# A mixture-of-experts encoder: 64 slots for the last wide expert, a new order of its last units, and halves at the opening and the close

### Which function is being tuned?

```python
def swiglu(x, wg, wu, wd):
    return (jax.nn.silu(x @ wg) * (x @ wu)) @ wd

def moe_swiglu(x, w_router, b_router, wg, wu, wd):
    logits = (x @ w_router).astype(jnp.float32) + b_router.astype(jnp.float32)
    top_v, top_i = lax.top_k(logits, TOP_K)
    top_w = jax.nn.softmax(top_v, axis=-1)
    combine = jnp.sum(jax.nn.one_hot(top_i, N_EXPERTS, dtype=jnp.float32) * top_w[..., None], axis=-2)
    out = jnp.zeros_like(x)
    for e in range(N_EXPERTS):
        out = out + combine[..., e:e + 1] * swiglu(x, wg[e], wu[e], wd[e])
    return out

for l in range(DEPTH):
    h = layer_norm(ALPHA * x + hybrid_mixer(x, ...), ln1_g[l], ln1_b[l])
    f = swiglu(h, ...) if l % 2 == 0 else moe_swiglu(h, ...)
    x = layer_norm(ALPHA * h + f, ln2_g[l], ln2_b[l])
```

### Which lines change?

- The last pair's wide item gets 64 slots in place of 96: two groups of 32 slots, not three. Its slots are written twice side by side, so that a scatter of either half of the columns reads its own 64 rows.
- In the second column block of the last pair, the wide item's downs come ahead of the narrow item's last gate unit, and the wide hidden values are turned one unit earlier.
- The sums of the tail that need the tokens and the wide item (four each) are put behind the second and third unit of the narrow ups; before, they stood around the last of those ups and the first narrow down.
- The very last unit comes by two transfers of 1 MB, and TensorE waits for the second only at its second half.
- At the start the second weight unit is loaded, rounded and subtracted in two halves, and the first parts of x are issued from the two queues in another way.

```diff
--- before.py
+++ after.py
@@ -52,7 +52,7 @@
 
 
 FULL, NARROW, SIDE = 128, 64, 32
-ITEM_CAP = [96, NARROW, 96, NARROW, FULL, NARROW, 96, NARROW]
+ITEM_CAP = [96, NARROW, 96, NARROW, FULL, NARROW, NARROW, NARROW]
 ITEM_RANK = [0, 4, 2, 5, 1, 6, 3, 7]
 SECOND = (0, 2)
 CANDIDATES = E + len(SECOND)
@@ -100,7 +100,8 @@
 
     g, d = range(GATE_UNITS), range(DOWN_UNITS[b])
     if (p, b) == (PAIRS - 1, EXP_BLOCKS - 1):
-        return [("A", "g", g), ("B", "g", g[:1]), ("A", "u", g), ("B", "g", g[1:]), ("A", "d", d), ("B", "u", g), ("B", "d", d)]
+        return [("A", "g", g), ("B", "g", g[:1]), ("A", "u", g), ("B", "g", g[1:3]), ("A", "d", d), ("B", "g", g[3:]), ("B", "u", g),
+                ("B", "d", d)]
     return [("A", "g", g), ("B", "g", g), ("A", "u", g), ("B", "u", g), ("A", "d", d), ("B", "d", d)]
 
 
@@ -115,7 +116,7 @@
 
 def turned_a_after(p, b):
 
-    return ("B", "g", 2) if (p, b) == (PAIRS - 1, EXP_BLOCKS - 1) else ("B", "u", 0)
+    return ("B", "g", 1) if (p, b) == (PAIRS - 1, EXP_BLOCKS - 1) else ("B", "u", 0)
 
 
 def turned_b_after(p, b):
@@ -449,7 +450,8 @@
         landed = [sem(f"landed{n}") for n in range(RAW)]
         fetched = [sem(f"fetched{n}") for n in range(RING)]
         x_in = [[sem(f"x_in{t}_{n}") for n in range(2)] for t in range(TT)]
-        first_in = [sem(f"first_in{n}") for n in range(3)]
+        first_in = [sem(f"first_in{n}") for n in range(4)]
+        last_in = sem("last_in")
         tokens_in, consts_in, par_in, gatew_in, poolw_in, ln_in, out_done = map(sem, (
             "tokens_in", "consts_in", "par_in", "gatew_in", "poolw_in", "ln_in", "out_done"))
 
@@ -657,12 +659,14 @@
                 sp.dma_start(xf[:, t, 4 * n:4 * n + 4, :].rearrange("p k c -> p (k c)"), x_cols[t, n]) \
                     .then_inc(x_in[t][n], 16)
 
+            load_x(0, 0)
             for n in range(4):
                 c = slice(n * FBLK, (n + 1) * FBLK)
                 sp.dma_start(raw_of(0)[:, c], front[0, :, c]).then_inc(first_in[n] if n < 3 else landed[0], 16)
-            load_x(0, 1)
             load_x(1, 1)
-            load(1)
+            for n in range(2):
+                c = slice(n * 2 * FBLK, (n + 1) * 2 * FBLK)
+                sp.dma_start(raw_of(1)[:, c], front[1, :, c]).then_inc(landed[1] if n else first_in[3], 16)
             load(2)
             sp.dma_start(side[:, 0:GATE_W], gates_d).then_inc(gatew_in, 16)
             load(3)
@@ -673,6 +677,11 @@
             sp.dma_start(tokens[:].rearrange("p t d -> p (t d)"), x_rows).then_inc(tokens_in, 16)
             for n in range(RAW, FRONT_UNITS):
                 load(n)
+
+            def fetch_last(s, src, landed_at):
+                for n in range(2):
+                    c = slice(n * EUNIT // 2, (n + 1) * EUNIT // 2)
+                    sp.dma_start(ring[s][:, c], src[:, c]).then_inc(last_in if n else landed_at[0], 16)
 
             def fetch(s, kind, b, src, landed_at):
                 sp.dma_start(ring[s][:, 0:width_of(kind, b)], src).then_inc(landed_at[0], 16)
@@ -703,7 +712,10 @@
                     ring_free(SLOT[n])
                 else:
                     sp.wait_ge(unit_done, done(BEFORE[n]))
-                fetch(SLOT[n], kind, b, expert_source(kind, b, q, experts[p, stream]), landing(n))
+                if n < N_UNITS - 1:
+                    fetch(SLOT[n], kind, b, expert_source(kind, b, q, experts[p, stream]), landing(n))
+                else:
+                    fetch_last(SLOT[n], expert_source(kind, b, q, experts[p, stream]), landing(n))
 
             sp.wait_ge(table_ready, 1)
             n_over = sp.value_load(order_int[0:1, MAX_ITEMS + 2:MAX_ITEMS + 3], min_val=0, max_val=MAX_OVER)
@@ -832,13 +844,18 @@
                     act.wait_ge(unit_done, n - HIGH + 1)
                 if n == 0:
                     a.copy(w_hi[:, 0, 3 * FBLK:], raw_of(0)[:, 3 * FBLK:]).then_inc(hi_ready, 1)
+                elif n == 1:
+                    a.copy(w_hi[:, 1, 2 * FBLK:], raw_of(1)[:, 2 * FBLK:]).then_inc(hi_ready, 1)
                 else:
                     a.copy(w_hi[:, n % HIGH, :], raw_of(n)).then_inc(hi_ready, 1)
 
             def round_first(n):
                 act.wait_ge(first_in[n], 16)
-                c = slice(n * FBLK, (n + 1) * FBLK)
-                a.copy(w_hi[:, 0, c], raw_of(0)[:, c]).then_inc(hi_first, 1)
+                if n < 3:
+                    c = slice(n * FBLK, (n + 1) * FBLK)
+                    a.copy(w_hi[:, 0, c], raw_of(0)[:, c]).then_inc(hi_first, 1)
+                else:
+                    a.copy(w_hi[:, 1, 0:2 * FBLK], raw_of(1)[:, 0:2 * FBLK]).then_inc(hi_first, 1)
 
             def ahead():
 
@@ -1020,8 +1037,8 @@
                 norm_std(3, 1)
                 ahead()
 
-            for t in range(TT):
-                act.dma_start(xf[:, t, 0:4, :].rearrange("p k c -> p (k c)"), x_cols[t, 0]).then_inc(x_in[t][0], 16)
+            for t, n in ((1, 0), (0, 1)):
+                act.dma_start(xf[:, t, 4 * n:4 * n + 4, :].rearrange("p k c -> p (k c)"), x_cols[t, n]).then_inc(x_in[t][n], 16)
             x_high(0, 0, 0)
             round_first(0)
             x_high(0, 1, 0)
@@ -1030,6 +1047,7 @@
             ahead()
             x_high(0, 0, 1)
             x_high(0, 1, 1)
+            round_first(3)
             ahead()
             ahead()
             for l in range(LAYERS):
@@ -1199,6 +1217,10 @@
                                     w_hi[:, 0, 3 * FBLK:].bitcast(F32), ALU.subtract).then_inc(lo_ready, 1)
                     return
                 dve.wait_ge(hi_ready, n + 1)
+                if n == 1:
+                    v.tensor_tensor(w_lo[:, 1, 2 * FBLK:], raw_of(1)[:, 2 * FBLK:],
+                                    w_hi[:, 1, 2 * FBLK:].bitcast(F32), ALU.subtract).then_inc(lo_ready, 1)
+                    return
                 if n >= SPLIT:
                     dve.wait_ge(unit_done, n - SPLIT + 1)
                 v.tensor_tensor(w_lo[:, n % SPLIT, :], raw_of(n), w_hi[:, n % HIGH, :].bitcast(F32),
@@ -1206,8 +1228,11 @@
 
             def subtract_first(n):
                 dve.wait_ge(hi_first, n + 1)
-                c = slice(n * FBLK, (n + 1) * FBLK)
-                v.tensor_tensor(w_lo[:, 0, c], raw_of(0)[:, c], w_hi[:, 0, c].bitcast(F32), ALU.subtract) \
+                if n < 3:
+                    u, c = 0, slice(n * FBLK, (n + 1) * FBLK)
+                else:
+                    u, c = 1, slice(0, 2 * FBLK)
+                v.tensor_tensor(w_lo[:, u, c], raw_of(u)[:, c], w_hi[:, u, c].bitcast(F32), ALU.subtract) \
                     .then_inc(lo_first, 1)
 
             def ahead():
@@ -1471,6 +1496,7 @@
             ahead()
             x_low_half(0, 0, 1)
             x_low_half(0, 1, 1)
+            subtract_first(3)
             ahead()
             for l in range(LAYERS):
                 mixer(l)
@@ -1571,7 +1597,12 @@
                         .then_inc(pick_b, 1)
 
             def wide_slots(p, slot_of, combine_of):
+                twice = iota[:, 0:NARROW].unsqueeze(1).to_broadcast([P, 2, NARROW])
                 for t in range(TT):
+                    if p < PAIRS and CAP_A[p] == NARROW:
+                        v.tensor_scalar(slots_of(p)[:, 0, t, :].rearrange("p (a c) -> p a c", a=2), twice, slot_of(t),
+                                        combine_of(t), ALU.is_equal, ALU.mult).then_inc(pickc_ready, 1)
+                        continue
                     v.tensor_scalar(slots_of(p)[:, 0, t, :], iota, slot_of(t), combine_of(t), ALU.is_equal, ALU.mult) \
                         .then_inc(pickc_ready, 1)
 
@@ -1710,7 +1741,8 @@
                 dve.wait_ge(ysa_ready, p + 1)
                 for g in range(BANKS_A[p]):
                     for j in range(4):
-                        ins = v.tensor_copy(y_a[g * SIDE:(g + 1) * SIDE, j * (D // 4):(j + 1) * (D // 4)],
+                        row = g * SIDE + (NARROW * (j // 2) if CAP_A[p] == NARROW else 0)
+                        ins = v.tensor_copy(y_a[row:row + SIDE, j * (D // 4):(j + 1) * (D // 4)],
                                             y_q[j * SIDE:(j + 1) * SIDE, g, :])
                 ins.then_inc(ya_placed, 1)
 
@@ -1900,11 +1932,15 @@
                 def values(t, halves_):
                     for half in halves_:
                         n = mixer_unit(l, "v", half)
-                        if t == 0 and n:
+                        if t == 0 and n > 1:
                             arrived(n)
                         tile_arrived(2 * l, t, half)
                         w = parts_of(n, FBLK)
                         for kk in range(4):
+                            if t == 0 and n == 1 and kk == 0:
+                                pe.wait_ge(lo_first, 4)
+                            elif t == 0 and n == 1 and kk == 2:
+                                arrived(n)
                             last = product(bank[t][:, :], x_parts(4 * half + kk, slice(t * P, (t + 1) * P)),
```

(21 more changed lines are left out.)

### Where does the old version spend its time?

How to read it: one execution, slowest core, us unless ns; L and a number is a source line. 1 busy time by engine, 2 the same in 40 slices (tenths; PEclk the granted TensorE clock), 3 DMA queues, 4 the chain that set the end, 5 groups by cost and what they waited for, 6 DMA issues and landing times.

```text
span 1236.5 us, 20520 instructions
## 1 busy us (share of the span) xinstructions
PE 1211.2 (98%) x9113; PEld 735.9 (60%) x9113; DVE 457.0 (37%) x668; ACT 346.1 (28%) x432; POOL 83.4 (7%) x108
## 2 busy tenths in 40 slices
PE   8999999999999999999999999999999999999996
PEld 7997888887998533444433534565567762344442
DVE  5988644447886401000100000164664631010013
ACT  5575444335562010000000000054454530000001
POOL 0652000000470000000000000000000000000000
PEclk8999999999999999999999999999999999999998
DMA  9736545553437999999999999999999999999993
GB/s 371 285 143 236 208 174 201 176 199 116 157 146 283 363 385 427 418 426 427 427 427 427 424 425 427 426 427 429 427 425 425 428 426 427 428 426 424 427 422 134
DMA packets 38843, 426.60 MB, mean 345 GB/s; under 512 B 4320, under 2 KB 4448, under 8 KB 7392
## 3 DMA queue, kind: packets, MB, share of 16 engines
q1 hardware_dynamic: 37440, 421.06, 82.6%
q0 software_dynamic: 1024, 3.67, 0.9%
q10 hardware_dynamic: 288, 0.52, 0.1%
HBM read 424.19 MB, written 1.05 MB: 344 GB/s over the span
## 4 chain that ended last, share of the span: by engine, by line
PE 89%; DVE 5%; DMA 3%; ACT 1%; issue 1%; SPq 0%; DVEq 0%; ACTq 0%
PE bank L2234 18%; PE bank L2263 15%; PE bank L1830 11%; PE bank L1832 11%; PE bank L1831 11%; PE bank L2255 8%; PE bank L2225 8%; DMA ring<-in_wgu 2%; PE bank L2142 2%; DVE w_lo L1204 2%; PE bank L2165 1%; PE bank L2270 1%; ACT w_hi L836 1%; DMA ring<-in_front 1%; PE bank L2170 1%
## 5 line engine op out<-in xcount | busy, mean ns | idle before, releaser
L2234 PE MATMUL bank<-ring,arena 128*32 128x512 f32 (+1 forms) x2304 | 220.0, 540 | 0.7 <-issue 0.7
L2263 PE MATMUL bank<-ring,arena 128*64 128x384 f32 (+1 forms) x1024 | 198.2, 542 | 0.5 <-DMA ring<-in_wgu 0.5
L1678 DVE TENSOR_TENSOR arena<-arena,bank 128x1536 f32<-128x1536 f32 (+4 forms) x16 | 22.1, 1379 | 427.3 <-PE bank L2234 349.9
L2234 PEld LDWEIGHTS bank<-ring,arena 128*32 128x32 f32 x2304 | 74.1, 110 | 144.0 <-issue 143.9
L1204 DVE TENSOR_TENSOR w_lo<-ring,w_hi 128x2048 fp32r<-128x2048 f32 x60 | 138.7, 2318 | 50.9 <-PE bank L1832 45.5
L2263 PEld LDWEIGHTS bank<-ring,arena 128*64 128x64 f32 x1024 | 71.2, 137 | 120.0 <-issue 118.6
L836 ACT CAST w_hi<-ring 128x2048 fp32r<-128x2048 f32 x60 | 114.0, 1910 | 72.8 <-PE bank L1832 65.3
L1705 DVE TENSOR_TENSOR ring_fast<-ring,ring_fast 128x1024 fp32r<-128x1024 f32 (+1 forms) x92 | 102.5, 1131 | 61.2 <-ACT ring_fast L1096 58.1
L2225 PE MATMUL bank<-ring,arena 128*32 128x256 f32 x2016 | 112.1, 380 | 0.0
L1096 ACT CAST ring_fast<-ring 128x1024 fp32r<-128x1024 f32 (+1 forms) x92 | 88.1, 976 | 45.4 <-PE bank L1832 32.6
L2255 PE MATMUL bank<-ring,arena 128*64 128x512 f32 x448 | 99.4, 596 | 0.0
(11 more groups left out here) (263 smaller groups left out, 1372.9 us busy)
## 6 DMA issues: line engine op xcount, KB each, us to landing
ring<-in_wgu SPq DMA_DIRECT2D x64, 2048.0 KB, 24.5
ring<-in_wd_exp SPq DMA_DIRECT2D x56, 2048.0 KB, 23.2
ring<-in_wgu SPq DMA_DIRECT2D x64, 1536.0 KB, 18.3
ring<-in_front SPq DMA_DIRECT2D x60, 1024.0 KB, 4.9
arena<-in_ln POOLq DMA_DIRECT2D x6, 512.0 KB, 4.9
ring<-in_front SPq DMA_DIRECT2D x4, 256.0 KB, 5.3
tokens<-in_x_rows SPq DMA_DIRECT2D x1, 1024.0 KB, 22.9
ring<-in_ln SPq DMA_DIRECT2D x2, 512.0 KB, 4.5
```

Source lines behind the costliest of these rows:

```text
L2234: last = mm(bank[WORK_A + g][j * SIDE:(j + 1) * SIDE, 0:QUARTER[b]], left, w[:, c0:c0 + QUARTER[b]], start=k == 0, stop=k == DK - 1)
L2263: last = mm(bank[(GATE_B if kind == "g" else UP_B) + m][h * NARROW:(h + 1) * NARROW, 0:QUARTER[b]], xg_n[:, k, :], w[:, c0:c0 + QUARTER[b] ...
```

### What were the times without the change?

| | |
|---|---|
| time, median of 3 runs | 1238.41 us (1235.43 to 1239.78) |
| the profiled execution: time, span | 1238.36 us, 1236.5 us |
| TensorE (PE) busy | 1211.2 us, 98% of the span |
| VectorE (DVE), ScalarE (ACT) busy | 457.0 us, 346.1 us |
| chain of waits by engine | PE 89%, DVE 5%, DMA 3% |
| DMA rate from about 464 us to 1206 us | 421 to 432 GB/s |
| granted TensorE clock, mean | 0.992 of full |

### What was expected?

The prediction took the kernel to be bound by transfers where the change acts most, with DMA full at 426 GB/s from 464 us. It summed 1238.4 - 5.5 (end) - 4.5 (opening) = 1228.4 us, range 1223.5 to 1233.5 us.

### Faster or slower?

Run time went up by 16.3%.

| | before | changed |
|---|---|---|
| time, median | 1239.1 us (1235.43 to 1240.7, 4 runs) | 1439.82 us (1439.05 to 1442.71, 4 runs) |
| ratio, 95% interval | | 1.1629 (1.1598 to 1.1661) |
| span of the profiled execution | 1236.5 us | 1437.2 us |
| TensorE busy | 1211.2 us | 1358.8 us |
| read from HBM | 424.19 MB | 468.23 MB |

What follows compares the result with a forecast made beforehand.

Steps and rivals of the forecast that it cites:

- the improbable case: Last pair's wide item: the fourth-largest expert holds over 64 tokens, so an extra item runs; about 1332 us, slower 0.07.
- The price of the extra item: Extra item for tokens over the slots: 44 MB at 426 GB/s adds 103 us, for about 1332 us.
- The end: Last pair: TensorE ready at each landing, last product near 1217.2 us in place of 1222.7 us, 5.5 us earlier.
- The opening: Kernel start: second unit's first half comes in time; 2.5 us less standing still, 2.9 us from the clock, counted as 4.5 us.
- The rival of the clock: Last pair: many short waits bring the clock to 0.50, last downs take twice as long; near 1234 us, no separate chance.

### Why was the prediction wrong: the improbable case was the real one?

**The main cause.** The forecast of 1228.4 us rests on the last pair's wide expert, the fourth-largest, having at most 64 tokens; all that could make the kernel slower was given a chance of 0.07. That step failed. The expert has 65 to 96 tokens: kernels that flag it above 64 run an extra item, kernels that flag it above 96 do not. The extra item, one more pass over that expert's weights for the tokens beyond its slots, costs the 200 us. Left out of the changed kernel, the time is 1235.52 us, ratio to the kernel before 0.9988 (0.9978 to 0.9997); forced on the kernel before, with nothing of the change in it, it gives 1434.47 us; with one number of the changed kernel set back to 96 slots the time is 1238.74 us. A profile shows how long slots take and not how many are filled; 96 slots without an extra item tell only that the count is at most 96. What was missing was the count itself, which the given inputs settle. The prediction said that no row shows the counts, and bet on them.

**The price of the extra item was half of the real one.** The prediction named this case and gave it 103 us: 44 MB at 426 GB/s. It took 197 us (forced on the kernel before) to 204 us (changed kernel with and without it, 1439.82 - 1235.52; the two were measured apart, and the kernel before had medians of 1239.1 and 1237.47 us beside them). The step that failed was the limit: the main stage is bound by transfers, and the same was taken for the extra item. But an item of 128 slots in plain float32 is bound by TensorE. In the changed kernel four units of the extra item's gates take 27.75 us, 6.94 us each, against 4.9 us for a transfer of 2 MB at 426 GB/s. With half of the extra item's product columns left out of the changed kernel the time fell by 63.0 us, which no transfer-bound item would do. In spans, the changed kernel with the extra item is 204.6 us longer than without it:

| from the end of the last narrow down, changed kernel with the extra item | us |
|---|---|
| until the first weights are there (1219.05 to 1227.61) | 8.6 |
| products (six pieces of the chain) | 149.9 |
| between them: activations, hidden values, turns, copies | 16.3 |
| scatter of the extra item and the adds (1393.8 to 1404.5) | 10.7 |
| tail sums, made a second time, at a granted clock of 0.50 (1404.5 to 1427.4) | 23.0 |
| last norm and the stores | 9.8 |
| same stretch without the extra item (1218.8 to 1232.6) | -13.8 |
| sum | 204.5 |

The first weights are fetched only after the last main unit is used up, though the transfers had ended about 6 us earlier, and no second stream works while the extra item's values are made: the two streams of a pair hide that time from each other, an item alone does not. The tail sums are made twice in this path, and the clock adds to them: with the extra item forced on the kernel before, the same number of sums took 13.6 us, as the granted clock came back to 1.00.

The Trainium skill's page "TensorE: Matmul & The Clock Gate", section "Why this matters for your kernels", says that matmuls with few output rows run at the same time when each has its own group of columns of the array. The trace agrees: 192 matmul records of 32 slots (four units of an item with 96 slots) take 15.69 us, 82 ns each, while 64 records of 128 slots and the same 384 columns take 20.92 us, 327 ns each. The time goes by slots, so 128 slots cost four groups of 32. The extra item holds only the 1 to 32 tokens beyond 64, which one group of 32 slots would have taken; by these rows its products would then be about a quarter of 149.9 us, some 37 us, and the transfers of 103 us would be the limit. That is an estimate and was not tried.

**The gain without the extra item was forecast at 10 us and is 2.0 us** (1237.47 to 1235.52 us). So with 64 tokens or fewer the kernel would have taken about 1235.5 us, 7 us more than forecast. Two terms were too large.

- *The end: 5.5 us forecast.* The step was that TensorE stands ready at each landing, so that only half a unit runs after the last one. Right was that 64 slots turn into waits for weights: from 1080 to 1140 us TensorE was busy 46.41 us of 60 us in the changed kernel, at the same 426 GB/s. But those waits end with the second of the last four ups. With the extra item left out, from 1191.55 us on TensorE had 3.70 + 1.99 us of tail sums ahead of the last two ups, 2.0 us of standing still for the last hidden values and their copy, and 10.52 us of downs, and ended at 1218.8 us, nearly 6 us after the last weights (about 1213 us). Before, token sums of 2.84 us ran while the last hidden values were made, and two more sums while they were copied, so that TensorE did not stand still there. With 96 slots and all else of the change the kernel is no faster than before, 1.0014 (1.0004 to 1.0025); the 64 slots give 3.2 us. Counted from the start of the expert stage, the last down ended after 808.9 and 809.1 us in the two traces of the old order, after 810.6 us in the new order with 96 slots, and after 806.2 to 807.0 us in the three traces with 64 slots. So the end gave 2 to 3 us and not 5.5 us. The sum had a slip besides: half a unit of 1.8 us after 1215 us gives 1216.8 us, not 1217.2 us. Splitting the last unit's transfer gave nothing here, as both halves were there before the last down began.
- *The opening: 4.5 us forecast.* The first step was right: the halves came in time, the granted clock stayed at 1.00 in 16 to 22 us where it had been 0.50, and the gate matmuls began at 19.1 us in place of 24.5 us. Both ends of that vary: a second trace of the old opening had them at 23.4 us, and the changed kernel without the extra item at 20.8 us, where the clock was down for part of 7.5 to 13.5 us instead (0.69 and 0.73). What the prediction mis-sized is how much later waits take back. The expert stage began at 412.8 us in place of 413.8 us: new waits gave most of the gain back. One of 2.17 us at 35 us is for banks that ScalarE empties: its first such copy starts at 34.75 us, before at 34.43 us. It did not move with TensorE, since ScalarE works in a fixed order and its rounding waits for the next weight units to land, the longest time until 24.44 us. Before, the same rounding began at 22.67 us: in the new opening these units landed later. The rounding behind it began at 25.16 and 25.19 us in two traces of the old opening and at 26.58 to 27.24 us in four of the new one; why the units land later was not tried. Others of 1.9 us each, at about 83 us and in the second layer, are for GpSimd. TensorE's waits in the changed kernel (us in total, times, longest) have them. The timeline of ScalarE has the rounding that waits and the copies, and then the same rounding in the kernel before:

```profile
PE bank L2022 <- POOL arena L782: 3.8, 2, 1.9
...
PE bank L1862 <- ACT arena L909: 3.8, 2, 2.2
```

```profile
24.44 1.91 ACT L850 CAST w_hi<-ring 128x2048 fp32r<-128x2048 f32 x1 [4.66 <-DMA ring<-in_front]
...
34.75 1.20 ACT L909 COPY arena<-bank 128x256 f32<-128x256 f32 x4
```

```profile
22.67 1.92 ACT L836 CAST w_hi<-ring 128x2048 fp32r<-128x2048 f32 x1 [3.22 <-DMA ring<-in_front]
```

An earlier start reaches the end only as far as the slower engines that follow are early too. Over the profiled runs the stage began at 413.8 and 412.3 us with the old opening, and at 412.8, 412.1, 411.8 and 411.1 us with the new one. The means differ by about 1 us, which is no more than the scatter within either group; what is left of the opening's gain is small and not well measured.

**The rival of the clock hardly showed.** The prediction feared that many short waits in the last pair would bring the granted clock down to 0.50, so that the last downs take twice as long. In the changed kernel the waits for weights were 0.6 to 2.2 us each, at most one per unit, and the clock was 1.00 in every window from 1020 to 1220 us. Without the extra item one wait was 2.88 us, and the mean clock of 1110 to 1120 us, right behind it, was 0.83; two units there took 8.78 us, where the two last downs of the kernel before took 7.09 us. From 1120 us on it was 1.00 again, and the last downs took 10.52 us in both kernels.

```profile
1110.63 8.78 PE L2293 MATMUL bank<-ring,arena 128*64 128x512 f32 x32 [2.88 <-DMA ring<-in_wd_exp]
```

### What carries over to other kernels?

Where a capacity decides between a fast path and an extra pass, the price of one slot too few belongs to the first line of the estimate: here 200 us against a gain of 3.2 us, which pays only if the chance of an overflow is below about 1.6% (3.2 / 203). A profile shows the capacity and not the load, so count the load of the given inputs before a capacity is cut. And price the extra pass by its own limit and its own slots: what is hidden in a paired, transfer-bound stage (products, activations, tail sums) stands bare in a lone item.

### What did the runs show of the hardware?

The tail of the changed kernel ran at half clock. Windows of it, columns as before, PEclk the third from the end:

```profile
1393.00:1400.00 7.00, 4.71 (x12) 1.65 (x10) 3.73 (x6) 1.66 (x2) 0.00 (x0) 1.00 0.00 0
1400.00:1404.40 4.40, 0.20 (x1) 0.00 (x0) 0.76 (x2) 0.00 (x0) 0.00 (x0) 0.78 0.01 2
1404.40:1427.40 23.00, 22.92 (x24) 6.67 (x24) 2.31 (x4) 0.29 (x1) 0.00 (x0) 0.50 0.00 0
```

TensorE had stood still for 4.26 us, and then 24 matmul records in float32, without a pause, did not bring the clock from 1.2 GHz back to 2.4 GHz in 23 us. The changed kernel with half of the extra item's products shows the same: 0.50 from 1342 to 1365 us. In the kernel before with a forced extra item the same number of records followed a stop of 4.25 us, but there the clock came back: it was 0.50 from 1410 to 1412 us and 1.00 from 1414 us on, a mean of 0.85:

```profile
1410.00:1420.00 10.00, 10.00 (x19) 3.12 (x18) 1.62 (x4) 0.29 (x1) 0.00 (x0) 0.85 0.00 0
```

The Trainium skill's page "TensorE: Matmul & The Clock Gate", section "Part 1: The HAM clock gate", says that sustained activity releases the clock. The run with the forced item agrees, and the 23 us of busy TensorE at 0.50 do not. What kept the clock down was not tried.

GpSimd's subtraction of 128x256 elements (L782) took 0.73 to 0.75 us alone and 2.89 us while VectorE subtracted 128x2048 elements from two tiles (L1226, 2.28 us from 68.59 us):

```profile
68.58 2.88 POOL L782 TENSOR_TENSOR arena<-arena 128x256 f32<-128x256 f32 x1
```

```profile
68.59 2.28 DVE L1226 TENSOR_TENSOR w_lo<-ring,w_hi 128x2048 fp32r<-128x2048 f32 x1
```

It happened again at 80.67 us (2.65 us), and that one is what TensorE waited for. The Trainium skill's "GPSIMD Engine Reference", section "Specifications", says that GpSimd shares its SBUF interfaces with VectorE, with contention when VectorE's instruction has two SBUF inputs; the trace agrees.
